# The shared expert's first product of token tile 0 ahead of the context tile's transposes

**Profile.** One profiled execution on the slowest core, in us unless ns is written; L12 is line 12 of the kernel. 1 busy time (PEld: TensorE's weight loads), 2 busy tenths in 40 slices (PEclk: granted clock), 3 DMA queues, 4 the chain that ended last, 5 costly groups with the idle time before them and its releaser, 6 DMA issues. The chain is left out here.

```text
span 1345.5 us, 26903 instructions
## 1 busy us (share of the span) xinstructions
PE 1261.4 (94%) x8920; PEld 716.8 (53%) x8920; DVE 531.0 (39%) x1734; ACT 314.7 (23%) x676; POOL 314.9 (23%) x385
## 2 busy tenths in 40 slices
PE   5999999788989979899999999999999999999777
PEld 3544554566754534555555555555555555555344
DVE  1265078586814454232333323233332323333148
ACT  4121111165122221222222222222222222222111
POOL 4021330230010000233333333333333333333200
PEclk9899899889899979999999999999999999999889
DMA  9845943782156140844697798999999999683197
GB/s 353 264 145 182 241 133 133 221 204 90 66 214 246 73 162 0 308 184 159 264 412 267 280 414 345 414 358 416 392 414 393 396 416 376 270 334 131 43 408 294
DMA packets 109579, 350.43 MB, mean 260 GB/s; under 512 B 33125, under 2 KB 39028, under 8 KB 90080
## 3 DMA queue, kind: packets, MB, share of 16 engines
q1 hardware_dynamic: 87344, 302.54, 59.3%
q0 software_dynamic: 20608, 45.09, 9.0%
q10 hardware_dynamic: 1584, 2.23, 0.5%
HBM read 484.98 MB, written 47.52 MB: 396 GB/s over the span
## 5 line engine op out<-in xcount | busy, mean ns | idle before, releaser
L1984 PE MATMUL banks<-rings,hT 128*64 128x256 f32 x3712 | 420.3, 379 | 2.4 <-ACT hT L1874 1.2
L1984 PEld LDWEIGHTS banks<-rings,hT 128*64 128x64 f32 x3712 | 265.5, 137 | 186.0 <-issue 68.2
L2007 PE MATMUL banks<-downs,hT 128*64 128x512 f32 x928 | 223.5, 603 | 1.0 <-DVE hT L1944 0.4
L1847 POOL DMA_INDIRECT h<-h2D,toks x117 | 118.2, 1010 | 425.8 <-DVE kept L1911 413.2
L1874 ACT ACTIVATE hT<-banks 128x512 f32<-128x512 f32 x116 | 69.3, 597 | 374.6 <-PE banks L1971 371.4
L1860 POOL DMA_INDIRECT yD<-hT,dest x116 | 118.0, 1017 | 131.9 <-ACT hT L1888 69.9
L1944 DVE COPY hT<-banks 128x128 f32<-128x128 f32 x116 | 33.8, 292 | 284.0 <-PE banks L1995 284.0
L1888 ACT ACTIVATE hT<-banks,gain 128x512 f32<-128x512 f32 x116 | 79.7, 687 | 181.5 <-PE banks L2007 172.4
L2007 PEld LDWEIGHTS banks<-downs,hT 128*64 128x64 f32 x928 | 56.7, 138 | 68.3 <-issue 68.2
L1901 DVE COPY info<-wparts 128x20 bf16 x118 | 21.4, 181 | 154.4 <-issue 153.3
L779 PE MATMUL banks<-hT,rings 128*128 128x512 f32 (+1 forms) x256 | 74.6, 452 | 0.0
(11 more groups left out here) (453 smaller groups left out, 1437.7 us busy)
## 6 DMA issues: line engine op xcount, KB each, us to landing
rings<-w_e_gate SPq DMA_DIRECT2D x116, 1024.0 KB
rings<-w_e_up SPq DMA_DIRECT2D x116, 1024.0 KB
downs<-w_e_down SPq DMA_DIRECT2D x116, 1024.0 KB
rings<-w_ada SPq DMA_DIRECT2D x12, 2048.0 KB, 9.8
rings<-yD SPq DMA_DIRECT2D x7, 2048.0 KB, 17.7
rings<-w_in SPq DMA_DIRECT2D x4, 2048.0 KB, 11.7
rings<-matD SPq DMA_DIRECT2D x3, 2048.0 KB, 14.3
matD<-rings SPq DMA_DIRECT2D x2, 2048.0 KB
```

Source lines behind the costliest of these rows:

```text
L1847: pool.indirect_dma_start(out=xg[u], out_offset=None, in_=k.h2D, bounds_check=2 * TOK - 1, oob_is_err=False, in_offset=bass.IndirectOffset ...
L1984: last = pe.matmul(bank[par][h * SB:(h + 1) * SB, 0:F].rearrange("p (x f) -> p x f", x=2), lhsT=lhsT, rhs=w[:, kk, :, h * FH:(h + 1) * FH] ...
L2007: last = pe.matmul(bank[4 + par][h * SB:(h + 1) * SB, :], lhsT=hidT[par][:, kk, :], rhs=down[:, kk * D + h * 512:kk * D + (h + 1) * 512], ...
```

**Starting point.**

| what | value |
| --- | --- |
| time, median of 3 runs | 1348.97 us (1346.29 to 1353.34) |
| time of the profiled execution | 1347.28 us |
| its span in the trace | 1345.5 us |
| mean granted clock of TensorE | 0.964 |
| busy, TensorE matmuls | 1261.4 us (94%) |
| busy, TensorE weight loads | 716.8 us (53%) |
| busy, VectorE | 531.0 us (39%) |
| busy, ScalarE | 314.7 us (23%) |
| busy, GpSimd | 314.9 us (23%) |

**Computes.**

```
def _layer(x, mod, p, ctx):
    ...
    mixed = jnp.concatenate([ya, yb, yc], axis=-1) @ p['w_out']
    x = x + g1 * _rmsnorm(mixed, p['g_post_mix'])
    h = _rmsnorm(x, p['g_pre_ffn']) * (1 + sc2) + sh2
    x = x + g2 * _rmsnorm(_moe(h, p), p['g_post_ffn'])

def _moe(h, p):
    scores = jax.nn.sigmoid(xf.astype(f32) @ p['w_router'].astype(f32))
    ...
    shared = (jax.nn.silu(xf @ p['w_s_gate']) * (xf @ p['w_s_up'])) @ p['w_s_down']
    return (acc[:t_] + shared).reshape(b_, l_, d_)
```

**Patch.**

`up(0)`, the shared expert's first product of token tile 0, is issued ahead of `turn(4)`, the context tile's transposes, instead of behind `logits(4)`. The projection of tile 4 is then still held in banks 0 and 1, so `up` writes banks 2 and 3, and the transposes of the shared expert and the small products of the routing take banks 0 and 1 for it. `up(0)` waits there for the shared expert's first two weights and for tile 3's new residual, the last reader of banks 2 and 3.

```
-        act.activation(hidT[:, :, :], bank[2][:, 0:2 * P]...
+        act.activation(hidT[:, :, :], bank[0][:, 0:2 * P]...
...
-            act.activation(sgate, bank[t % 2][:, 0:F], ACT.Silu).then_inc(silu_ready, 1)
+            act.activation(sgate, bank[2 + t % 2][:, 0:F], ACT.Silu).then_inc(silu_ready, 1)
...
-            tt(hid[t % 2], sgate, bank[t % 2][:, F:2 * F], ALU.mult).then_inc(hid_ready, 1)
+            tt(hid[t % 2], sgate, bank[2 + t % 2][:, F:2 * F], ALU.mult).then_inc(hid_ready, 1)
...
+        def up(t):
+            if t >= 2:
+                pe.wait_ge(hid_ready, t - 1)
+            for kk in range(KD):
+                last = pe.matmul(bank[2 + t % 2][:, :].rearrange("p (x f) -> p x f", x=2), lhsT=hT[:, kk, t * P:(t + 1) * P],
+                                 rhs=gu[:, kk], start=(kk == 0), stop=(kk == KD - 1))
+            last.then_inc(gu_ready, 1)
+
         mixed(0)
         mixed(1)
         for t in range(NT):
+            if t == CTX_T:
+
+                pe.wait_ge(ws_in, 32)
+                pe.wait_ge(x1_ready, CTX_T)
+                up(0)
             turn(t)
             if t + 2 < NT:
                 mixed(t + 2)
             logits(t)
-        pe.wait_ge(ws_in, 32)
         pe.wait_ge(wsd_in, 16)
...
         pe.wait_ge(x1_ready, NT)
...
-        up(0)
         up(1)
         rest(0)
         positions()
```

More of the change, by code:

```diff
@@ L1456, in shared_out @@
             act.wait_ge(dn_ready, t)
-        act.activation(hidT[:, :, :], bank[2][:, 0:2 * P].rearrange("p (k n) -> p k n", k=2), ACT.Copy).then_inc(hidT_ready, 1)
+        act.activation(hidT[:, :, :], bank[0][:, 0:2 * P].rearrange("p (k n) -> p k n", k=2), ACT.Copy).then_inc(hidT_ready, 1)
         act.wait_ge(dn_ready, t + 1)
@@ L1580, in _ @@
         dve.wait_ge(sorted_ready, 1)
-        v(cp(sorted_[:, :, :], bank[3][:, 0:2 * NE].rearrange("p (x s) -> p x s", x=2)))
+        v(cp(sorted_[:, :, :], bank[1][:, 0:2 * NE].rearrange("p (x s) -> p x s", x=2)))
         count, expert = sorted_[:, 0, :], sorted_[:, 1, :]
@@ L1605, in _ @@
         words = k.table[0:1, 2, :]
-        v(cp(words, bank[3][0:1, :]))
+        v(cp(words, bank[1][0:1, :]))
         ts(k.table[0:1, 0, :], words, NE - 1, None, ALU.bitwise_and)
@@ L1650, in logits @@
             last.then_inc(logit_ready, 1)
+        gu = ring[2][:, :].rearrange("p (x k f) -> p k x f", x=2, k=KD)
+        down = k.dn[2][:, :].rearrange("p (k n) -> p k n", k=2)
+        def up(t):
[5 more added lines that the diff above has]
+            last.then_inc(gu_ready, 1)
         mixed(0)
@@ L1657, in _ @@
             logits(t)
-        pe.wait_ge(ws_in, 32)
         pe.wait_ge(wsd_in, 16)
-        gu = ring[2][:, :].rearrange("p (x k f) -> p k x f", x=2, k=KD)
-        down = k.dn[2][:, :].rearrange("p (k n) -> p k n", k=2)
         pe.wait_ge(x1_ready, NT)
[L1664 to L1670, removed]
         def rest(t):
@@ L1676, in rest @@
             for kk in range(2):
-                last = pe.transpose(bank[2][:, kk * P:(kk + 1) * P], hid[t % 2][:, kk:F:2], ident[:, :])
+                last = pe.transpose(bank[0][:, kk * P:(kk + 1) * P], hid[t % 2][:, kk:F:2], ident[:, :])
             last.then_inc(hid_t, 1)
@@ L1702, in order @@
             pe.wait_ge(sort_ready, 1)
-            pe.matmul(bank[3][:, 0:NE], lhsT=visits_b[:, :], rhs=sort[:, :], start=True, stop=True)
-            pe.matmul(bank[3][:, NE:2 * NE], lhsT=expert_b[:, :], rhs=sort[:, :], start=True, stop=True).then_inc(sorted_ready, 1)
+            pe.matmul(bank[1][:, 0:NE], lhsT=visits_b[:, :], rhs=sort[:, :], start=True, stop=True)
+            pe.matmul(bank[1][:, NE:2 * NE], lhsT=expert_b[:, :], rhs=sort[:, :], start=True, stop=True).then_inc(sorted_ready, 1)
         def table():
@@ L1708, in table @@
             for u in range(U):
-                last = pe.transpose(bank[3][0:1, u * P:(u + 1) * P], word[:, u:u + 1], ident[:, :])
+                last = pe.transpose(bank[1][0:1, u * P:(u + 1) * P], word[:, u:u + 1], ident[:, :])
             last.then_inc(table_t, 1)
-        up(0)
         up(1)
```

**Outcome.** Faster: a run takes 0.59% less time than it did.

The kernel takes 0.9941 times as long as before, 95% interval 0.9923 to 0.9959, over 20 runs of each: a median of 1341.52 us (1336.01 to 1349.64) against 1349.26 us (1345.17 to 1358.42). By the ratio, that is 8.0 us faster, between 5.5 and 10.4 (1349.26 times 0.0059, 0.0041 and 0.0077). The profiled execution took 1338.37 us, its span 1336.5 us.

What follows compares the result with a forecast made beforehand. The prediction took TensorE's program order to set the pace where the change acts. Moved product 6.9 us, transposes 0.9, scores 1.7 and second product 0.8 gave 10.3, less 0.3 for routing: 10.0 us net, 1339.0 us, range 1333.5 to 1345.0.

Steps and rivals of the forecast that it cites:

- the term of 6.9 us: TensorE ahead of the context tile's transposes: one shared expert product moves into the 8.27 us hole, 6.9 us off the path.
- full clock behind the hole: TensorE behind the moved product: full clock saves 0.9 us in the transposes, 1.7 in the scores, 0.8 in the second product.
- 4.63 us wait for the first hidden tile: VectorE, ahead of the routing's selection: its 4.63 us wait goes because the product is made early.
- 8 to 10 us earlier: Routing: without VectorE's wait and with scores 2.6 us sooner, the selection `positions` needs is ready about 8 to 10 us earlier.
- 0.3 us back: Routing: 0.3 us taken off the 10.3 us sum, in case the routing can't fully follow.
- The forecast's doubt: Experts' loop: if transfers, with a share of 1.00 at 401 GB/s, are the true pace, part of the lead is lost.
- the 10.0 us of the forecast: Whole kernel: net gain of 10.0 us, from 10.3 us together less 0.3 us for the routing.
- its 1339.0 us: Whole kernel: predicted time after the change, 1339.0 us, with a range of 1333.5 to 1345.0.
- the chance of 0.79: Whole kernel: chance 0.79 of faster by over 0.5%, against 0.18 of within 0.5% and 0.03 of slower.

**Why the prediction was right about the cause and too high in one term.**

- **Main cause: 7 us of TensorE's own work moved from its path into time in which it stood idle.** The forecast put the shared expert's first product into the 8.27 us hole that TensorE had while VectorE normed the last tile. That is what the trace shows: 8.27 us of idle time became 1.40, and the path from tile 3's router scores to the first expert product shrank from 79.61 to 72.48 us. A product of the same size added to the hole, with the old one left where it was, gave only 0.27 us; the other 6.86 us come from the move. A product at full speed takes 6.97 us from its start to that of the next work, so the term of 6.9 us was right.
- **The step that failed: full clock behind the hole.** The forecast took 3.4 us for it: 0.9 from the transposes, 1.7 from the last tile's scores, 0.8 from the second product. Measured, from start to start: the transposes with the wait behind them went from 3.14 to 2.26 us, so 0.88 as forecast; the scores from 3.47 to 3.30, so 0.17. The second product lost: it took 8.79 us for 6.97 at full speed, 1.82 too long, where before the change the first two together had taken 14.93 us for 13.94, 0.99 too long; that is 0.83 lost. Together 0.2 us instead of 3.4. The forecast argued from tile 3, where a 1.18 us gap had left the scores at 2.00 us. Around the last tile's transposes 1.40 us of idle time come on top: TensorE worked for 1.09 of 3.60 us there, and the granted clock of the next 3.40 us was 0.54, close to the lower of its two levels, 1.2 GHz of 2.4.
- **What the fall costs.** With 1.25 us of added products that nobody reads in the wait behind the transposes the clock stayed at full, the scores took 2.00 us, the second product 7.08, and the path 69.21 us. So between these two traces, one execution each, the fall costs 3.27 us, and the move alone did not spare it. With added products ahead of the transposes instead, the scores were fast as well, but the clock fell in the second product, which took 8.78 us. Timed runs do not show the gain: with both waits filled, ten of them gave 0.9956 of the old kernel's time (0.9929 to 0.9983), no less than the 0.9941 of the change alone. Whether the idle time or the light work of the transposes lets the clock fall was not separated.
- The Trainium skill, "TensorE: Matmul & The Clock Gate", Part 1, says that a gate passes fewer or more of the clock's pulses by how busy the array has been of late, and that activity releases it; the trace agrees, with 0.54 behind 1.09 us of work in 3.60, and 1.00 where that wait was filled. The same part of the Trainium skill says that the gate's watch on activity does not start anew with the kernel, so that the point at which the clock rises shifts from run to run. A fall that shifts in the same way would fit the product in the hole, which took 7.08 to 7.09 us in four traces and 8.78 in one, with the same work of TensorE just ahead of it; no run here shows the cause of that one.
- **The routing followed.** The forecast had VectorE's 4.63 us wait for the first hidden tile go, the selection of the experts come 8 to 10 us earlier, and took 0.3 us back for its coming late. The wait went. The selection is ready 27.30 us behind the start of tile 3's scores (494.08 - 466.78) where it was 33.68 before, so 6.4 us earlier and not 8 to 10, for the last tile's scores came 1.0 us sooner (0.88 and 0.17, less 0.06 lost ahead of the transposes) and not 2.6. It was early enough even so: the path from the end of the first two products, where `rest(0)` starts, to the first expert product is as long as before (47.80 us in both), and nothing was to be taken back. The wait was not worth anything of its own: with it taken off the selection's way in the old kernel, the selection came 6.0 us sooner and the path was 79.98 us, the time 0.9997 of the old kernel's (0.997 to 1.0024).
- **The banks only allow the move.** With the banks exchanged and the product in its old place the path was 79.82 us.
- **The loop hands the lead through.** From the first expert product to the end it is 796.3 us before and 797.2 after. The forecast's doubt, that transfers with a share of 1.00 set the pace of the loop and part of the lead is lost, did not come true: the start 9.9 us earlier in the trace (549.17 to 539.26, of which 2.8 us lie ahead of the edited code) left an end 9.0 us earlier.
- **The sum.** 6.97 from the moved product, 0.88 and 0.17 from the clock, 0.83 lost to it, 0.06 lost ahead of the transposes: 7.13 us on the path. The timed runs give 8.0, between 5.5 and 10.4, and hold that; the 10.0 us of the forecast lie near their edge, and its 1339.0 us is 2.5 us under the median of 1341.52. That it lies so near is in part luck: a third of the sum did not come, the path gave 7.13 us of the 10.0, and the 0.9 us between that and the timed 8.0 are within the interval and traced to nothing. With nothing for the clock the same sum gives 6.6 us and 1342.4 us, nearer to what was measured. The case to which the forecast gave the chance of 0.79, faster by over 0.5%, came true only just: 0.59%, with an interval from 0.41% to 0.77%.

**What to carry to other kernels.**

Look for a hole on the engine that sets the pace, and for work behind it that has its inputs already: moved in, it was worth its own length here. A copy of it added to the hole, with the original left in place, shows what filling the hole is worth apart from the move. Don't book the clock as won because a hole got smaller: here 1.40 us of it were left, with a wait of 1.17 us close behind, and the clock still fell. Test such a term with a few short products in the remaining gaps, in more than one trace. A wait on an engine that the path does not pass through is worth nothing as long as its result comes before the path needs it.

**What the runs showed of the hardware.**

The clock can fall behind the light stretch, in dense work that has already begun: with the gap ahead of the transposes filled, the scores ran at full speed (2.00 us) and the product behind them took 8.78 us instead of 7.08. Likewise the same work, the scores of tile 3 and the product after them, ran at full speed in four traces (7.08 to 7.09 us for the product) and saw a fall in one (8.78 us). So a single profile that shows full speed behind such a stretch does not promise it for every run. The same holds on a larger scale: from 300 to 440 us, in code that no edit touched, the mean clock lay between 0.89 and 0.98 in the eight traces, and the lower it was, the later tile 3's scores started, by up to 10 us. What sets it there is not shown.
